# An 8-core transformer block with its loads and gate units in a new order and the second norm's rows stored in bf16

### What is the reference?

```python
def reference(x, c, ...):
    mod = jax.nn.silu(c) @ ada_w + ada_b
    sh_m, sc_m, gt_m, sh_f, sc_f, gt_f = split(mod, 6)

    h = _rmsnorm(x, mix_pre_g) * (1.0 + sc_m) + sh_m
    y = _mixer(h, ...)      # u,q,k,v,g,gates = h @ w_in; pooling branch and retention
                            # branch, merged by sigmoid gates, then @ w_out
    x = x + gt_m * _rmsnorm(y, mix_post_g)          # this is x1

    h = _rmsnorm(x, ffn_pre_g) * (1.0 + sc_f) + sh_f    # the "second norm"
    y = jnp.square(jax.nn.relu(h @ w_ff1)) @ w_ff2
    return x + gt_f * _rmsnorm(y, ffn_post_g)
```

### What was edited?

The first loads are issued in another order: `w_g` and two of the four first modulation slabs (`ada_load`) come after the squares of tiles 9, 11 and 13, `w_q`, `w_k` and `w_v` after all 16, and x from tile 8 on waits for `w_u`. The end of retention is reordered: gate unit 0 stands ahead of the last transposes of q and k, and the last tile's output behind unit 3. The rows of the second norm are made on the spot: after `y_back` of tile t has left x1 in `xs`, `f_front` squares it there and `f_back` scales it into a bf16 buffer (`ROWS`). Rows 0 to 3 stay in place and are transposed in block 2 of the gate units, where it was block 3. Rows 4 to 15 are stored to a new tensor `rows` and loaded from there into `xn` for the feed-forward part. Tiles 8 to 15 use the four places `xnE`, which share memory with `w2_6`, so that slab's load waits for the last two row stores. In the feed-forward part, `ff2` waits for hidden slab by slab, the banks of tiles 2 and 3 of the first block are other ones, and the last tile's norm, sum and store are done in two halves.

```diff
     x1_d = nc.dram_tensor("x1d", [S_TOK, D], F32, kind="Internal").ap()
...
-        stE = at("stE", MB + 16 * KB, [128, D], F32)
-        xnE = [at(f"xnE{i}", MB + 20 * KB + i * 2 * KB, [128, D], BF16) for i in range(2)]
+        xnE = [at(f"xnE{i}", MB + 16 * KB + i * 2 * KB, [128, D], BF16) for i in range(4)]
...
         gates_w = [[gate0[0], gate_sg[0]], [gate0[1], gate_sg[1]]]
-        XN0 = [xn[0], xn[1], xnE[0], xnE[1]]
+
...
+        FF = (0, 7, 13, 19, 25)
...
-        FOLD_AT = {2 + n: n for n in range(8)}
+        FOLD_AT = {4 + n: n for n in range(8)}
...
-        PAIR = [0, 1, 0, 1, 2, 0] + [(m - 5) % 3 for m in range(6, 64)]
+        PAIR = [0, 1, 0, 1, 0, 1] + [(m - 4) % 3 for m in range(6, 64)]
...
                     q.wait_ge(sem["l_a1"], 16)
                 if t >= 8:
+                    q.wait_ge(sem["l_u"], 16)
                     q.wait_ge(sem["dve_xnb"], t - 7)
                 eng.dma_start(out=xr[t % 8][:], in_=x_d[t * 128:(t + 1) * 128, :]).then_inc(sem[f"xl{t % 8}"], 16)
...
-                eng.dma_start(out=stE[:], in_=x1_d[tl * 128:(tl + 1) * 128, :]).then_inc(sem["stE"], 16)
-
-            res_load(("m", 0), x_d)
+            def row_store(t):
+                q.wait_ge(sem["dve_xn"], t + 1)
+                if t >= 6:
+                    q.wait_ge(sem[f"rs{t % 2}"], row_no(t - 2))
+                eng.dma_start(out=row_d[t * 128:(t + 1) * 128, :], in_=ROWS[t][:]).then_inc(sem[f"rs{t % 2}"], 16)
+
+            def row_load(b, tl):
+                t = b * 4 + tl
+                q.wait_ge(sem[f"rs{t % 2}"], row_no(14 + t % 2))
+                if t < 6:
+                    q.wait_ge(sem["dve_hid"], 32)
+                else:
+                    q.wait_ge(sem["pe_h2"], t - 1)
+                    q.wait_ge(sem[f"rl{t % 2}"], row_no(t - 2))
+                eng.dma_start(out=xn[t % 2][:], in_=row_d[t * 128:(t + 1) * 128, :]).then_inc(sem[f"rl{t % 2}"], 16)
+
+            res_load(0, x_d)
             for t in range(NT):
                 if t + 1 < NT:
-                    res_load(("m", t + 1), x_d)
-                if 3 <= t <= 6:
-                    early(t - 3)
-                res_store(("m", t), x1_d)
-
-            def prep(b, tl):
-                t = b * 4 + tl
-                s_ = tl % 2
-                slot_free(("p", b, tl))
-                q.wait_ge(sem[f"xo{s_}"], 16 * (t // 2 + 1))
-                eng.dma_start(out=xs[s_][:], in_=x1_d[t * 128:(t + 1) * 128, :]).then_inc(sem[f"xs{s_}"], 16)
-
+                    res_load(t + 1, x_d)
+                res_store(t, x1_d)
+                if t >= 5:
+                    row_store(t - 1)
+            row_store(15)
+            res_load(NT, x1_d)
             for b in range(NB):
...
+                for tl in range(4):
+                    n = NT + b * 4 + tl
+                    if tl < 2 and b < 3:
+                        row_load(b + 1, 2 * tl)
+                        row_load(b + 1, 2 * tl + 1)
+                    if n + 1 < 2 * NT:
+                        res_load(n + 1, x1_d)
+                    if n + 1 < 2 * NT:
+                        res_store(n, out_d)
+            for h in range(2):
+                q.wait_ge(sem["dve_y"], 2 * NT + h)
+                eng.dma_start(out=out_d[(NT - 1) * 128:NT * 128, h * 512:(h + 1) * 512], in_=xs[1][:, h * 512:(h + 1) * 512]
+                              ).then_inc(sem["xo1"], 16)
...
             ada_load(3)
             eng.dma_start(out=w_u[:], in_=slab(win_d, 0)).then_inc(sem["l_u"], 16)
-            eng.dma_start(out=w_g[:], in_=slab(win_d, 2048)).then_inc(sem["l_g"], 16)
-            ada_load(0)
             q.wait_ge(sem["cf_l"], 16)
             for t in range(NT):
                 q.wait_ge(sem["act_sq"], t + 1)
                 power(ssq[:, t:t + 1], sme[:, t:t + 1], srs[:, t:t + 1], "pool_rs")
-                if t == 3:
+                if t == 9:
+                    eng.dma_start(out=w_g[:], in_=slab(win_d, 2048)).then_inc(sem["l_g"], 16)
+                elif t == 11:
+                    ada_load(0)
+                elif t == 13:
                     ada_load(1)
-                elif t == 6:
-                    eng.dma_start(out=w_q[:], in_=slab(win_d, 512)).then_inc(sem["l_q"], 16)
-                elif t == 9:
-                    eng.dma_start(out=w_k[:], in_=slab(win_d, 1024)).then_inc(sem["l_k"], 16)
-                elif t == 12:
-                    eng.dma_start(out=w_v[:], in_=slab(win_d, 1536)).then_inc(sem["l_v"], 16)
+            eng.dma_start(out=w_q[:], in_=slab(win_d, 512)).then_inc(sem["l_q"], 16)
+            eng.dma_start(out=w_k[:], in_=slab(win_d, 1024)).then_inc(sem["l_k"], 16)
+            eng.dma_start(out=w_v[:], in_=slab(win_d, 1536)).then_inc(sem["l_v"], 16)
...
-                if i == 11:
+                if i == 13:
...
@@ -512,10 +489,12 @@
             w1_load(7)
             for b in range(NB):
                 for dc in range(8):
-                    if b == 2 and dc % 2 == 0:
-                        f_power(dc // 2)
-                    if b and dc % 2:
-                        y_power(b * 4 - 4 + dc // 2)
+                    t = b * 4 - 4 + dc // 2
+                    if dc % 2:
+                        if t >= 0:
+                            y_power(t)
+                    elif t >= 1:
+                        f_power(t - 1)
...
+            f_power(11)
             for tl in range(4):
                 y_power(12 + tl)
+                f_power(12 + tl)
...
-                elif tl == 2:
-                    q.wait_ge(sem["pe_h2"], 4)
-                    w2_load(6)
+            q.wait_ge(sem["rs0"], row_no(14))
+            q.wait_ge(sem["rs1"], row_no(15))
+            w2_load(6)
             q.wait_ge(sem["pe_y"], NT)
             w2_load(5)
             q.wait_ge(sem["pe_f1"], 32)
             w2_load(7)
...
+            for n in range(NT, 2 * NT - 1):
+                y_power(n)
+
+            q.wait_ge(sem["act_ysq"], 2 * NT)
+            eng.tensor_scalar(out=stat[:, 34:35], in0=stat[:, 33:34], scalar1=1.0 / D, scalar2=EPS, op0=ALU.mult, op1=ALU.add
+                              ).then_inc(sem["pool_t"], 1)
+            pt[0] += 1
+            q.wait_ge(sem["pool_t"], pt[0])
+            q.wait_ge(sem["act_ysq"], 2 * NT + 1)
+            eng.tensor_scalar(out=stat[:, 37:38], in0=stat[:, 36:37], scalar1=1.0 / D, scalar2=stat[:, 34:35], op0=ALU.mult,
+                              op1=ALU.add).then_inc(sem["pool_t"], 1)
+            pt[0] += 1
+            q.wait_ge(sem["pool_t"], pt[0])
+            eng.tensor_tensor(out=stat[:, 35:36], in0=stat[:, 37:38], in1=nh[:, 0:1], op=ALU.pow).then_inc(sem["pool_y"], 1)
...
-                    q.wait_ge(sem["act_v"], NT)
                 elif PAIR[m] == 1:
                     q.wait_ge(sem["act_fold"], 8)
-                    q.wait_ge(sem["act_qk"], NT)
                 else:
                     q.wait_ge(sem["dve_R"], NT - 1)
...
+                if m == 0:
+                    q.wait_ge(sem["act_v"], NT)
+                elif m == 1:
+                    q.wait_ge(sem["act_qk"], NT)
                 if g == 0:
...
                     proj(w_q, i, 0).then_inc(sem["pe_q"], 1)
+                if i == NT:
+                    half_unit(0)
                 if 1 <= i <= NT:
                     turn_qk(i - 1)
...
-                q.wait_ge(sem["dve_ytmp"], 8 + tl)
-                transposes(psb(6), XN0[tl], 8).then_inc(sem["pe_h2"], 1)
+                q.wait_ge(sem["dve_ytmp"], 4 + tl)
+                transposes(psb(6), ROWS[tl], 8).then_inc(sem["pe_h2"], 1)
...
-                    if b == 3 and dc % 2 == 0:
+                    if b == 2 and dc % 2 == 0:
                         early_back(dc // 2)
...
+                    if b == 1 and f == 0:
+                        q.wait_ge(sem["dve_ytmp"], NT + 3)
...
             def ff2_pair():
 
-                q.wait_ge(sem["dve_hid"], 32)
                 q.wait_ge(sem["dve_ytmp"], NT)
                 for s_ in W2ORDER:
+                    q.wait_ge(sem["dve_hid"], 4 * s_ + 4)
                     q.wait_ge(sem[f"w2_{s_}"], 16)
...
             def ff2(b, tl):
                 t = b * 4 + tl
-                yb = (t % 2) * 2
-                q.wait_ge(sem["dve_hid"], b * 32 + 32)
-                q.wait_ge(sem["dve_ytmp"], NT + t - 1)
+                yb = 4 if t == 2 else (0 if t == 3 else (t % 2) * 2)
+                if t > 4:
+                    q.wait_ge(sem["dve_ytmp"], NT + t - 1)
+                elif t >= 3:
+                    q.wait_ge(sem["dve_ytmp"], NT + t - 2 if t == 3 else NT + 4)
+                else:
+                    q.wait_ge(sem["act_relu"], 32)
                 for half in range(2):
                     n = 0
                     for s_ in W2ORDER:
                         q.wait_ge(sem[f"w2_{s_}"], 16)
+                        q.wait_ge(sem["dve_hid"], b * 32 + 4 * s_ + 4)
                         for f in range(s_ * 4, s_ * 4 + 4):
...
+                    if t == NT - 1 and half == 0:
```

(173 more changed lines are left out.)

63 lines of the change are left out of this document (8 added, 55 removed).

### What did one profiled run look like?

The page is one execution under the profiler, slowest core; times in us unless marked ns, Lnnn a source line. Parts: engine busy times, 40 slices in busy tenths (PEclk is TensorE's granted clock), DMA queues, the critical chain, the costliest instruction groups (busy, mean ns, idle before and its releaser), DMA issues.

```text
span 966.7 us, 13790 instructions; the slowest of 8 cores (955.4 to 966.7 us)
## 1 busy us (share of the span) xinstructions
PE 872.9 (90%) x4834; PEld 417.9 (43%) x4834; DVE 437.7 (45%) x782; ACT 304.6 (32%) x574; POOL 160.3 (17%) x302
## 2 busy tenths in 40 slices
PE   1468898999899999899999996999999999999996
PEld 1234445565444444344444442444444444444442
DVE  4546887777533442546544313344133432244122
ACT  3242225655522331433333203233122322133100
POOL 4121036666500010110211001000000000000000
PEclk9999899999999999899999997999999999999998
DMA  9999666949495239452299933200131001310021
GB/s 205 218 213 140 79 85 77 139 56 129 48 184 75 76 89 193 141 111 87 63 194 211 199 75 121 97 1 13 75 109 66 0 23 66 109 44 1 1 88 66
DMA packets 52596, 95.92 MB, mean 99 GB/s; under 512 B 2720, under 2 KB 34736, under 8 KB 52528
## 3 DMA queue, kind: packets, MB, share of 16 engines
q0 software_dynamic: 37664, 43.13, 33.2%
q1 hardware_dynamic: 14864, 51.91, 15.9%
HBM read 121.36 MB, written 16.79 MB: 143 GB/s over the span
## 4 chain that ended last, share of the span: by engine, by line
PE 75%; DMA 8%; DVE 8%; issue 3%; ACT 2%; POOL 2%; DVEq 0%; POOLq 0%; ACTq 0%; SPq 0%
PE ps L834 23%; PE ps L870 17%; PE ps L718 10%; PE ps L637 6%; PE ps L793 5%; PE ps L729 5%; DMA adaP<-ada_w 3%; PE ps L854 3%; PE ps L587 2%; PE ps L574 2%; DMA stE<-x1d 1%; DMA x1d<-xs 1%; DMA xs<-x1d 1%; DVE hT L1206 1%; DMA xr<-x 1%
## 5 line engine op out<-in xcount | busy, mean ns | idle before, releaser
L870 PE MATMUL ps<-w,hidden 128*128 128x512 bf16 x896 | 196.6, 381 | 6.7 <-DVE hidden L1411 5.4
L834 PE MATMUL ps<-h2T,w 128*128 128x512 bf16 x768 | 166.2, 379 | 0.0
L870 PEld LDWEIGHTS ps<-w,hidden 128*128 128x128 bf16 x896 | 87.5, 98 | 112.5 <-issue 10.2
L1411 DVE TENSOR_TENSOR hidden<-relu 128x512 bf16<-128x512 f32 x128 | 87.8, 691 | 104.7 <-ACT relu L1057 104.5
L1057 ACT ACTIVATE relu<-ps 128x512 f32<-128x512 f32 x128 | 76.4, 597 | 140.7 <-PE ps L834 126.9
L834 PEld LDWEIGHTS ps<-h2T,w 128*128 128x128 bf16 x768 | 75.1, 98 | 90.6 <-issue 0.5
L388 POOL TENSOR_SCALAR stat<-stat 128x1 f32<-128x1 f32 x48 | 10.2, 213 | 590.0 <-ACT junk L999 381.0
L999 ACT ACTIVATE junk<-ps 128x1024 bf16<-128x1024 f32 x32 | 32.7, 1022 | 195.4 <-PE ps L870 124.8
L1370 DVE SCALAR_TENSOR_TENSOR tmp<-ps,stat,coef_f 128x1024 f32<-128x1024 f32 x16 | 20.5, 1284 | 138.4 <-POOL stat L392 138.4
L973 ACT ACTIVATE esc<-ps,cc 128x512 f32<-128x512 f32 x64 | 43.7, 687 | 91.7 <-PE ps L718 91.7
L718 PE MATMUL ps<-hT,gate_sg 128*128 128x512 bf16 x256 | 62.3, 387 | 4.2 <-DVE esc L1298 4.2
(11 more groups left out here) (169 smaller groups left out, 1046.8 us busy)
## 6 DMA issues: line engine op xcount, KB each, us to landing
w<-w_ff POOLq DMA_DIRECT2D x16, 1024.0 KB, 29.6
xs<-x1d SPq DMA_DIRECT2D x28, 512.0 KB, 4.1
xr<-x SPq DMA_DIRECT2D x16, 512.0 KB, 15.5
xs<-x SPq DMA_DIRECT2D x16, 512.0 KB, 4.5
x1d<-xs SPq DMA_DIRECT2D x16, 512.0 KB, 5.4
out<-xs SPq DMA_DIRECT2D x16, 512.0 KB, 2.9
adaP<-ada_w POOLq DMA_DIRECT2D x4, 1024.0 KB, 38.6
w_u<-ada_w POOLq DMA_DIRECT2D x3, 1024.0 KB, 12.0
```

Source lines behind the costliest of these rows:

```text
L834: ins = eng.matmul(ps[:, 4 + f % 2, :], lhsT=w1[s_][:, k, fo:fo + 128], rhs=h_t[:, k, :], start=k == 0, stop=k == 7)
L870: ins = eng.matmul(ps[:, yb + half, :], lhsT=hidden[:, f, tl * 128:(tl + 1) * 128], rhs=w2[s_][:, f % 4, half * 512:(half + 1) * 512], sta ...
L1411: eng.tensor_tensor(out=hidden[:, f, :], in0=relu_sc[min(b, 1)][f % 2][:], in1=relu_sc[min(b, 1)][f % 2][:], op=ALU.mult).then_inc(sem["dv ...
```

### How long did it take before?

| what | value |
|---|---|
| median of 3 runs | 964.99 us (964.12 to 965.55) |
| the profiled execution | 968.28 us, span of its slowest core 966.7 us |
| spans of the 8 cores | 955.4 to 966.7 us |
| TensorE (PE) busy | 872.9 us, 90% of the span |
| VectorE (DVE) busy | 437.7 us, 45% |
| ScalarE (ACT) busy | 304.6 us, 32% |
| GpSimd (POOL) busy | 160.3 us, 17% |
| mean granted TensorE clock of the slowest core | 0.981 |

### What did the forecast say?

The prediction took TensorE to bound the kernel, busy 872.9 of 966.7 us, and counted where it stands still: 965 - 12 - 2 - 7 - 13.5 - 7.3 - 1 + 5 = 927 us, range 915 to 943.

### Did it help?

The kernel now needs 3.5% less time.

| kernel | us, median | ratio to before, 95% interval | span and clock of the profiled core |
|---|---|---|---|
| before | 964.56 (963.5 to 965.55) | | 966.7, 0.981 |
| after | 930.79 | 0.9648 (0.9629 to 0.9666) | 929.0, 0.991 |

The change takes 33.8 us off, 3.5%.

A forecast was written before the change was run, and what follows sets the result against it.

The forecast's parts named there:

- the start: Start of the kernel: x and first weight slabs passing ahead of w_g and two modulation slabs gain 12 us.
- the blocks of the pooling branch on VectorE then start earlier: Start: after the reordered loads, VectorE's pooling blocks begin sooner; counted within the 12 us, no size of its own.
- The end of retention: End of retention: its reordering gains 2 us.
- The gate units: Second group of gate units: making rows from xs removes 4 us of esc wait and about 3 us of slow clock.
- The rows in the feed-forward part: Feed-forward, tiles 4 to 15: ready bf16 rows remove 10.5 us on xn, about 3 us slow clock and bank wait.
- The waits on hidden: Feed-forward part: waits of 5.4 and 1.9 us go, as each slab waits only for its own four; 7.3 us.
- The cost of w2_6: Feed-forward weight loads: w2_6 waits for row stores of tiles 14 and 15, w2_5 and w2_7 behind it; costs 5 us.
- the split tail: End of the kernel: splitting the last tile gains 1 us.

### Why was the prediction right on the time and wrong on what makes the start faster?

**The time.** Forecast were 927 us and a range of 915 to 943; measured were 930.8 us, 33.8 less than before. The forecast fall of 38 us agrees with the 37.7 us between the two profiled spans. It is 4 us too large for the medians; the sum was counted on the slowest core of one execution, which at 968.3 us was itself 3.3 us above the median of the kernel before (its slowest core took 966.7 us, while the medians of its two dies were 960.6 and 959.9). That the sum came out so near is in part luck: one of its two largest terms, the start, had a wrong cause. Between the medians of the dies (925.7 and 925.1 after) the fall is about 35 us.

**The main cause.** The largest single part of the gain is VectorE's order at the start: on VectorE a tile of x is scaled behind hT (the normed, transposed x) of three tiles earlier instead of four (the first sine table also stands behind tile 0, but the first hT starts at 31.5 us with the new order and 31.6 with the old). With that order alone put back the kernel took 946.4 us, 15.6 us more, nearly half of the gain. The old order made a ring. VectorE waited for the norm factor (srs) of tile t+4 before it made hT of the next tile; from tile 8 on that factor needs a square that ScalarE makes only after copying out a u unit; the u units need hT. TensorE's transposes then waited 20.8 us for hT, after the change 5.4 us. In the chain that ended last the kernel before goes round this ring once for two tiles (VectorE scales at 50.0, 57.7, 66.4 and 73.7 us), the kernel after once for three (47.3, 55.0 and 62.3 us).

**The start: right size, wrong cause.** This is the step that failed. The prediction gave 12 us to "The change lets x and the first weight slabs pass ahead of w_g and the last two modulation slabs", because the transfer queues were full while TensorE stood still. VectorE's new order, in the same diff, got no term. The first g unit does start 13.7 us earlier. But with the old load order put back the kernel took 931.9 us, 1 us more than after, which is within the noise, and put back together with VectorE's order it took 946.1 us, no more than with VectorE's order alone. So the term for the loads was worth about 1 us or nothing, and that the size of 12 was right is luck. Full queues stood beside the idle time and did not cause it: the wait that ended last was on hT and, behind it, on srs. The Trainium skill, page "Perfetto Trace Analysis", section "Optimization Strategy", says to look in the gaps of the engine of interest for the semaphore that blocks it. By that rule the wait of 20.8 us on hT was the one to follow, and the trace agrees: it is the wait that fell, to 5.4 us.

**The blocks of the pooling branch and retention.** The step that the blocks of the pooling branch on VectorE then start earlier held. But on the way to the second q projection 2.8 us of the 13.7 were given back, in a new wait of 8.9 us on mq, VectorE's product of a q projection (0.6 us before). In the kernel before given only the new start and the wait for hidden slab by slab, with the blocks of the pooling branch in their old form, that projection started at 120.3 us, in the kernel after at 123.2. The change also splits the second pooling block and puts the copy of gb, the bias of the g units, between its halves. The trace after shows VectorE idle there for 2.8 us, waiting for gb. It is the only idle time of VectorE from the start of that block to mq, and the other kernel, which starts the block at the same time (86.9 against 87.0 us), has none and comes to mq 2.9 us earlier (119.5 against 122.4 us). The split did shorten TensorE's wait on sgT from 4.3 to 1.2 us, but mq ends last there. It was not tried alone. The end of retention and the rest up to the first output projection became 4.0 us shorter where 2 were forecast; in sum the first output projection comes 14.9 us earlier, against 12 and 2.

**The gate units: right by the trace, tried by no run.** Forecast were 7 us for the wait on esc, a buffer of the gate units, and the slow clock behind it. The way from the first output projection to the first ff1 became 7.0 us shorter, with no wait on esc, where one of 4.2 us stood, and with the clock from 360 to 400 us at 1.00 where it was 0.91. On another core, that of the kernel with only the new start and the wait for hidden slab by slab, whose rows are the old ones, this wait was 3.0 us and the way only 4.5 us longer than after, so that the 7.0 belong to the profiled core.

**The rows in the feed-forward part: right by the trace, with one part too narrow.** Forecast were 13.5 us, because a row that is stored ready has no square, power and scaling behind its load. The waits on xn (these rows), 10.5 us, and on tmp, 1.4 us, are gone. The prediction named the square, power and scaling behind the load; the trace before shows that the load itself was also late. Its buffer xs was first freed by a sum (588.13 us) and a store of an output tile (589.42 us, 2.64 us long); the load landed at 596.2 us, and the work behind it took 3.1 us more. The load of a ready row goes into another buffer and needs neither. No run isolates the rows. The kernel before took 943.7 us when given only the new start and the wait for hidden slab by slab, so 13 us are left for the rows, the end of retention, the split block and the tail together. An estimate for the rows alone: that kernel went from the first ff1 to the last ff2 block in 420.1 us, the kernel after in 413.4, and with 4.4 us for the w2 slabs and 2.4 us for relu, both below, added back the rows gave about 13.5.

**The waits on hidden: 7.3 forecast, 5.5 measured.** With the old wait for all 32 pieces put back the kernel took 936.3 us. In blocks 1 to 3 all of it counts, 5.1 us of wait. In block 0 the 1.9 us change nothing, because the last w2 slabs land too late anyway: the paired matmul ends at 556.66 us with either wait.

**The cost of w2_6: 5 us forecast, 4.4 by the trace.** The load into this slab had to wait for the last row stores. The waits on w2 slabs are 3.0 us, and the 16 matmuls behind the longer one took 5.03 us where 16 at the full clock take 3.61, 1.4 us more. Issuing w2_5 before the wait for the last row stores brought nothing (932.2 us), although it filled a gap: the share of the 16 transfer engines from 520 to 530 us rose from 0.76 to 1.04. So the order of these two issues is not what costs. That the amount of transfer there is, as the share of 1.0 to 1.05 from 500 to 550 us suggests, was not tried.

**Not foreseen: 2.4 us on relu.** At the first ff1 ScalarE stands behind the square of tile 11, which waits for x1 until 458 us; the next relu, and with it TensorE, waits behind that square. This is part of the price of making the rows from x1 on the spot, for which the prediction had no term. From the start of the last ff2 block to the end the kernel became 1.0 us shorter, as forecast for the split tail.

### What carries over to other kernels?

A full transfer queue beside an idle engine is no proof that the transfers cause the idle time: here full queues stood beside it, and the old order of the loads cost 1 us at most. Follow the wait that ends last through each engine in turn, and look for a ring in which an engine with a fixed order waits for a later tile ahead of the work that the others need for an earlier one; moving the scaling by one tile was worth 15.6 us here. When two waits stand at the same place, removing one shows only the other (1.9 us on hidden, gone into the wait on w2). Cutting a block of work in two so that a waiting engine is served earlier can cost more than it gives, when the cut makes the serving engine wait itself (2.8 us of VectorE on gb). And a sum counted on the slowest core of one profile should be held against the medians of the dies before it is taken off the median time.

### What was not expected of the hardware?

The issue order of six slabs of 1 MB and half of x moved the time by only 1 us (931.9 with the old order against 930.8 us), although the DMA share stood at 0.9 to 1.1 from 20 to 60 us in the kernels before and after. After the 8.9 us of wait on mq TensorE ran at its lower level, 1.2 GHz: the first eight matmuls took 3.57 us, the same eight later 1.73, and the stretch from 120 to 140 us has a granted clock of 0.82. What VectorE's order gave at the start came in full to the end of the kernel: the first output projection starts 14.9 us later with VectorE's old order (310.4 against 295.5 us), as the first g unit does 14.1 us later, and the span of the slowest core is 14.7 us longer.
